# The output projection moved into the scan, with FFN weights cast in DRAM and the convolution's last tap on DVE

## What was changed

- The projection of tile f-2 is issued in step f of the scan, between the decays; only the last two tiles follow the scan. The SSD half of its input is read from the transposed tile in SBUF (its way through DRAM is gone), the retention half from DRAM. It uses the two PSUM banks of the unit projections. The residual addition on DVE, the squares and scalings on ScalarE and the roots on GpSimd go with it.
- During the scan, 56 DMAs cast 6 of 8 blocks of the first FFN weights and all of the second from float32 to bf16, DRAM to DRAM. After the scan these are loaded as bf16. Only 2 blocks of the first weights, not 4, are loaded before the scan.
- TensorE applies three taps; DVE adds the fourth in PSUM, two additions per unit, before the SiLU.
- In the state-only stretch the state matmuls stand one unit and one convolution later, and DVE scales the output weights in its second half instead of in the scan.

```diff
             def conv(g, i):
...
                 for j in range(2):
-                    for tap in range(4):
+                    for tap in range(3):
                         last = pe.matmul(bank(2 + 2 * (n % 2))[:, j * 256:(j + 1) * 256], lhsT=diag[:, (2 * i + j) * 4 + tap, :], rhs=xc[n % 3][:, j, tap:tap + 256],
-                                         start=(tap == 0), stop=(tap == 3), skip_group_check=True)
+                                         start=(tap == 0), stop=(tap == 2), skip_group_check=True)
...
+            def tap(g, i):
+
+                n = units(g) + i
+                dve.wait_ge(s("conv"), n + 1)
+                for j in range(2):
+                    b = 2 * i + j
+                    dve.scalar_tensor_tensor(out=bank(2 + 2 * (n % 2))[:, j * 256:(j + 1) * 256], in0=xc[n % 3][:, j, 3:259], scalar=cw[:, b, 3:4],
+                                             in1=bank(2 + 2 * (n % 2))[:, j * 256:(j + 1) * 256], op0=ALU.mult, op1=ALU.add).then_inc(s("tap"), 1)
+
+            def h_mid(f):
+                every_other(dve, "xo_in", f)
+                for nb in range(2):
+                    dve.wait_ge(s("wo_ps"), 2 * f + nb + 1)
+                    dve.tensor_tensor(out=xo[f % 2][:, nb * 512:(nb + 1) * 512], in0=bank((2 if f == NF - 1 else 0) + nb),
+                                      in1=xo[f % 2][:, nb * 512:(nb + 1) * 512], op=ALU.add).then_inc(s("ho"), 1)
...
                 for kc in range(16):
-                    last = pe.matmul(bank(2 * (f % 2) + nb), lhsT=yo[f % 3][:, kc, :], rhs=wO[:, kc, nb * 512:(nb + 1) * 512], start=(kc == 0), stop=(kc == 15))
+                    y = yo[f % 2][:, kc, :] if kc < 8 else ysT[f % 2][:, (kc - 8) * T:(kc - 7) * T]
+                    last = pe.matmul(bank(b), lhsT=y, rhs=wO[:, kc, nb * 512:(nb + 1) * 512], start=(kc == 0), stop=(kc == 15))
...
+                unit(g2, 3)
+                conv(g2, 2)
                 if g >= 0:
                     state_P(g)
-                unit(g2, 3)
-                conv(g2, 2)
...
                 decays(t, 0)
                 decays(t, 1)
+                if f >= 2:
+                    project_out(f - 2, 0)
+                    project_out(f - 2, 1)
                 if more:
                     unit(g + 1, 4 * j)
...
+            def w_cast(i):
+
+                if i < 24:
+                    kc, c = 2 + i // 4, (i % 4) * 1024
+                    pool.dma_start(out=w1_d[kc * T:(kc + 1) * T, c:c + 1024], in_=w_ff1[kc * T:(kc + 1) * T, c:c + 1024]).then_inc(s("w_cast"), 16)
+                else:
+                    i -= 24
+                    pool.dma_start(out=w2_d[i * T:(i + 1) * T, :], in_=w_ff2[i * T:(i + 1) * T, :]).then_inc(s("w_cast"), 16)
...
+            pool.wait_ge(s("w_cast"), 16 * 56)
+            pool.wait_ge(s("y_own_ps"), 2 * NF)
+            pool.wait_ge(s("y1g"), 2 * NF)
...
+            for i in range(6):
+                pool.dma_start(out=w1hi[:, i, :], in_=w1_d[(2 + i) * T:(3 + i) * T, :]).then_inc(s(f"w1hi_in{i}"), 16)
...
+                if f >= 2:
+                    h_mid(f - 2)
                 weigh(f, 0)
                 if f >= 1:
                     y_norm(f - 1)
                 weigh(f, 1)
                 if more and j == 0:
                     splits(g + 1)
+                if more:
+                    tap(g + 1, 4 * j)
+                    tap(g + 1, 4 * j + 1)
                 y_sum(f, 0)
+                if more:
+                    tap(g + 1, 4 * j + 2)
                 y_sum(f, 1)
...
+            y_norm(NF - 1)
+            h_mid(NF - 2)
+            for k in range(6):
+                dve.wait_ge(s(f"w1hi_in{k}"), 16)
+                rows_by(w1hi[:, k, :], 26 + k, "w1hi")
+                if k == 3:
+                    h_mid(NF - 1)
```

More of the change, by code:

```diff
@@ L124, in build_program @@
     yrT_d = nc.dram_tensor("yrT_scr", [NF * T, D], BF16, kind="Internal").ap()
-    ysT_d = nc.dram_tensor("ysT_scr", [NF * T, D], BF16, kind="Internal").ap()
+    w1_d = nc.dram_tensor("w1_scr", [D, D_FF], BF16, kind="Internal").ap()
+    w2_d = nc.dram_tensor("w2_scr", [D_FF, D], BF16, kind="Internal").ap()
     hm_d = nc.dram_tensor("hm_scr", [NF * T, D], F32, kind="Internal").ap()
@@ L170, in build_program @@
     wO = ca([T, 16, D], BF16)
-    w1lo = ca([T, 4, D_FF], BF16)
+    w1lo = ca([T, 2, D_FF], BF16)
+    A2 = ca.off
+    xo = [ca([T, D], F32) for _ in range(2)]
+    hnb = [ca([T, D], BF16) for _ in range(2)]
+    yo = [ca([T, 8, T], BF16) for _ in range(2)]
     ca = Carve(arena, W0, W1)
@@ L196, in build_program @@
     w2 = ca([T, 32, D], BF16)
[L197 to L200, removed]
+    ca = Carve(arena, W0, W1)
+    hTC = [ca([T, 8, 256], BF16) for _ in range(2)]
+    w1hi = ca([T, 6, D_FF], BF16)
+    finw = ca([T, D], F32)
+    dumpc = ca([T, D], BF16)
     rl = [ca([T, 512], BF16) for _ in range(2)]
[L202 to L205, removed]
     ca = Carve(arena, A0, A0 + 32 * KB)
@@ L208, in build_program @@
     hmC = [ca([T, D], F32) for _ in range(4)]
[L209 to L214, removed]
+    ca = Carve(arena, A2, A1)
     h2 = [ca([T, D], F32) for _ in range(2)]
@@ L253, in w1 @@
     def w1(kc):
-        return w1lo[:, kc, :] if kc < 4 else w1hi[:, kc - 4, :]
+        return w1lo[:, kc, :] if kc < 2 else w1hi[:, kc - 2, :]
     def pair(t):
@@ L444, in yo_in @@
             def yo_in(f):
[L445 to L455, removed]
@@ L456, in yo_in @@
-                sp.dma_start(out=yo[f % 3][:, 8:16, :].rearrange("p k t -> p (k t)"), in_=ysT_d[f * T:(f + 1) * T, :]).then_inc(s(f"yo_in{f % 3}"), 16)
+                if f >= 2:
+                    sp.wait_ge(s("wo_ps"), 2 * (f - 1))
+                every_other(sp, "yr_out", f)
+                sp.dma_start(out=yo[f % 2].rearrange("p k t -> p (k t)"), in_=yrT_d[f * T:(f + 1) * T, :]).then_inc(s(f"yo_in{f % 2}"), 16)
             def xo_in(f):
                 if f >= 2:
-                    sp.wait_ge(s("ho"), 2 * (f - 1))
-                else:
-                    sp.wait_ge(s("y_own_ps"), 2 * (NF - 2))
@@ L464, in xo_in, with ho_out @@
-                sp.dma_start(out=xo[f % 2][:], in_=xin[(NP + f) * T:(NP + f + 1) * T, :]).then_inc(s(f"xo_in{f % 2}"), 16)
+                    every_other(sp, "ho_out", f - 2)
+                    sp.wait_ge(s("hnb"), f - 1)
+                sp.dma_start(out=xo[f % 2][:], in_=xin[(NP + f) * T:(NP + f + 1) * T, :]).then_inc(s(f"xo_in{f % 2}"), 16)
+            def ho_out(f):
+                sp.wait_ge(s("ho"), 2 * f + 2)
+                sp.dma_start(out=hm_d[f * T:(f + 1) * T, :], in_=xo[f % 2][:]).then_inc(s(f"ho_out{f % 2}"), 16)
@@ new lines, in hb_out, with hTC_in @@
+            def hb_out(f):
+                sp.wait_ge(s("hnb"), f + 1)
+                sp.dma_start(out=hb_d[f * T:(f + 1) * T, :], in_=hnb[f % 2][:]).then_inc(s(f"hb_out{f % 2}"), 16)
+            def hTC_in(p):
+                if p >= 2:
+                    sp.wait_ge(s("u_ps"), 16 * (p - 1))
+                else:
+                    sp.wait_ge(s("y_own_ps"), 2 * NF)
+                for j in range(2):
+                    f = 2 * p + j
+                    every_other(sp, "hb_out", f)
+                    sp.dma_start_transpose(out=hTC[p % 2][:, :, j * T:(j + 1) * T], in_=hb_d[f * T:(f + 1) * T, :]).then_inc(s(f"hTC_in{p % 2}"), 16)
@@ L466, in _ @@
+            sp.wait_ge(s("proj"), blocks(NT))
+            for f in range(2):
+                xo_in(f)
+                yo_in(f)
             for f in range(NF):
@@ L468, in _ @@
                 g = pair(t)
+                if f >= 3:
+                    hb_out(f - 3)
+                    xo_in(f - 1)
                 if t + 1 < NT and slot(t) == 0:
@@ L474, in _ @@
                     x_transpose_S(t + 1)
-                if f >= 1:
-                    ys_out(f - 1)
+                if f >= 2:
+                    ho_out(f - 2)
+                    yo_in(f)
                 if f % 2 == 0 and g + 2 < NPAIR:
                     hS_in(g + 2)
-                if f >= NF - 2:
-                    yo_in(f - (NF - 2))
-                    xo_in(f - (NF - 2))
+            hb_out(NF - 3)
+            xo_in(NF - 1)
             ys_transpose(NF - 1)
[L483 to L488, removed]
-            def hb_out(f):
-                sp.wait_ge(s("hnb"), f + 1)
-                sp.dma_start(out=hb_d[f * T:(f + 1) * T, :], in_=hnb[f % 2][:]).then_inc(s(f"hb_out{f % 2}"), 16)
[L494 to L501, removed]
-                for j in range(2):
-                    f = 2 * p + j
-                    every_other(sp, "hb_out", f)
-                    sp.dma_start_transpose(out=hTC[p % 2][:, :, j * T:(j + 1) * T], in_=hb_d[f * T:(f + 1) * T, :]).then_inc(s(f"hTC_in{p % 2}"), 16)
[L507 to L517, removed]
+            ho_out(NF - 2)
+            hTC_in(0)
+            hb_out(NF - 2)
+            ho_out(NF - 1)
             hb_out(NF - 1)
@@ L645, in w_mid @@
```

(135 more changed lines are left out.)

16 lines of the change are left out of this document (2 added, 14 removed).

## The program it belongs to

```python
hn = _rmsnorm(h, norm1_w[i])
proj = (hn @ w_in[i]) * valid[None, :, None]
q, k, v, g, z, xbc, dt_raw = _split_cols(proj)
y_ret = _retention(q, k, v, g, pos, ret_norm_w[i])      # 8 heads, chunkwise-recurrent
y_ssd = _ssd(z, xbc, dt_raw, valid, conv_w[i], conv_b[i], dt_bias[i], a_log[i],
             d_skip[i], ssd_norm_w[i])                  # causal conv of 4 taps, then chunked scan
h = h + jnp.concatenate([y_ret, y_ssd], axis=-1) @ w_out[i]     # 2048 -> 1024
u = _rmsnorm(h, norm2_w[i]) @ w_ff1[i]                          # 1024 -> 4096
h = h + jnp.square(jax.nn.relu(u)) @ w_ff2[i]                   # 4096 -> 1024
...
return _rmsnorm(h, final_norm_w)[:, CHUNK:]

# inside _ssd
conv = lax.conv_general_dilated(
    xbc, conv_w[:, None, :].astype(xbc.dtype), window_strides=(1,),
    padding=[(SSD_CONV - 1, 0)], dimension_numbers=('NWC', 'WIO', 'NWC'),
    feature_group_count=SSD_CONV_DIM)
xbc = jax.nn.silu(conv + conv_b) * valid[None, :, None]
```

## Where the time went without the edit

| | before |
|---|---|
| median of 3 runs | 3098.93 us |
| profiled execution, slowest core | 3091.91 us, span 3090.4 us |
| TensorE matmul busy | 2842.1 us (92%) |
| DVE busy | 1195.0 us (39%) |
| ScalarE busy | 1231.0 us (40%) |
| GpSimd busy | 1122.6 us (36%) |
| HBM read, written | 183.15 MB, 76.02 MB |
| chain that ended last | PE 75%, DMA 10%, ACT 4%, issue 4%, DVE 4% |

### Its profile

The page is one execution under the profiler, slowest core; times in us unless marked ns, Lnnn a source line. Parts: engine busy times, 40 slices in busy tenths (PEclk is TensorE's granted clock), DMA queues, the critical chain, the costliest instruction groups (busy, mean ns, idle before and its releaser), DMA issues.

```text
span 3090.4 us, 60483 instructions; the slowest of 8 cores (3073.5 to 3090.4 us)
## 1 busy us (share of the span) xinstructions
PE 2842.1 (92%) x20403; PEld 1863.2 (60%) x20620; DVE 1195.0 (39%) x1877; ACT 1231.0 (40%) x2273; POOL 1122.6 (36%) x1438
## 2 busy tenths in 40 slices
PE   4899999999788789999999996699899999999998
PEld 2444444555477667777777772234576676766765
DVE  4344676666512212566666552012222222222221
ACT  2344334444255445677767662133222221221211
POOL 4777788888523222344444444011000000000000
PEclk9999999999899999999999998799999999999999
DMA  8955555665345443122222225998321121211210
GB/s 159 211 164 156 132 131 134 148 141 147 84 73 97 86 79 70 42 63 63 60 59 63 63 53 121 231 273 266 113 62 35 42 62 42 58 39 42 62 35 28
DMA packets 410745, 308.16 MB, mean 100 GB/s; under 512 B 333776, under 2 KB 342096, under 8 KB 410448
## 3 DMA queue, kind: packets, MB, share of 16 engines
q1 hardware_dynamic: 394320, 268.61, 33.2%
q0 software_dynamic: 16128, 35.69, 7.5%
HBM read 183.15 MB, written 76.02 MB: 84 GB/s over the span
## 4 chain that ended last, share of the span: by engine, by line
PE 75%; DMA 10%; ACT 4%; issue 4%; DVE 4%; POOL 2%; SPq 1%; DVEq 0%; ACTq 0%; POOLq 0%
PE ps L805 19%; PE ps L1156 15%; PE ps L1170 14%; PE ps L886 7%; PE ps L1010 5%; PE ps L906 5%; DMA arena<-arena 4%; PE ps L895 3%; DMA arena<-xin 2%; DMA hb_scr<-arena 2%; DVE arena L1588 1%; DMA arena<-ysT_scr 1%; PE ps L845 1%; PE ps L952 1%; DMA arena<-w_in 1%
## 5 line engine op out<-in xcount | busy, mean ns | idle before, releaser
L805 PE MATMUL ps<-arena 128*128 128x512 bf16 x3019 | 686.8, 382 | 42.1 <-DVE arena L1416 22.3
L805 PEld LDWEIGHTS ps<-arena 128*128 128x128 bf16 x3104 | 300.0, 98 | 388.6 <-issue 51.9
L571 POOL TENSOR_SCALAR st<-st 128x1 f32<-128x1 f32 (+2 forms) x193 | 44.6, 231 | 1181.4 <-ACT arena L1398 868.9
L1156 PE MATMUL ps<-arena 128*128 128x256 bf16 x4096 | 451.3, 273 | 8.2 <-DMA arena<-hb_scr 8.2
L886 PE MATMUL ps<-arena 128*128 128x256 bf16 x3680 | 448.4, 277 | 0.9
L1170 PE MATMUL ps<-arena 128*128 128x512 bf16 x2000 | 439.5, 379 | 2.5
L1156 PEld LDWEIGHTS ps<-arena 128*128 128x128 bf16 x4096 | 401.4, 98 | 59.0 <-issue 8.7
L886 PEld LDWEIGHTS ps<-arena 128*128 128x128 bf16 x3680 | 362.7, 99 | 56.7
L1170 PEld LDWEIGHTS ps<-arena 128*128 128x128 bf16 x2048 | 200.4, 98 | 238.2
L1406 ACT ACTIVATE arena<-ps 128x512 bf16<-128x512 f32 x256 | 152.8, 597 | 471.9 <-PE ps L1156 470.2
L1010 PE MATMUL ps<-arena 128*128 128x512 bf16 x1003 | 245.4, 407 | 57.9 <-DMA arena<-ysT_scr 50.8
(11 more groups left out here) (126 smaller groups left out, 3367.5 us busy)
## 6 DMA issues: line engine op xcount, KB each, us to landing
arena<-xin SPq DMA_DIRECT2D x97, 512.0 KB, 5.0
hnT_scr<-arena SPq DMA_DIRECT2D x33, 512.0 KB, 3.8
arena<-hnT_scr SPq DMA_DIRECT2D x33, 512.0 KB, 3.6
hm_scr<-arena SPq DMA_DIRECT2D x32, 512.0 KB, 8.6
arena<-hm_scr SPq DMA_DIRECT2D x32, 512.0 KB, 5.1
out<-arena SPq DMA_DIRECT2D x32, 512.0 KB, 2.6
arena<-aux SPq DMA_DIRECT2D x65, 128.0 KB, 3.1
arena<-w_in POOLq DMA_DIRECT2D x32, 256.0 KB, 14.6
```

The lines of the kernel that those rows point to most:

```text
L805: last = pe.matmul(bank(n % 3), lhsT=hnT[pair(t) % 2][:, kc, j:j + T], rhs=wR[:, kc, c0:c0 + 512], start=(kc == 0), stop=(kc == 7))
L1156: last = pe.matmul(bank(k % 4)[:, j * 256:(j + 1) * 256], lhsT=w1(kc)[:, c0:c0 + T], rhs=hTC[p % 2][:, kc, :], start=(kc == 0), stop=(kc = ...
```

## Timing with the edit

Run time went down by 1.0%.

The changed kernel takes 3064.77 us (median of 4 runs), the kernel before 3098.84 us (median of 4). The ratio is 0.990 with a 95% interval of 0.987 to 0.993: 34 us faster, clear of noise, and outside the range of 2950 to 3040 us.

The account below looks back on a forecast made before the run. The prediction took TensorE as the limit in the scan, with waits for transposed tiles before it and for DRAM tiles after. It summed 3099 - 54 - 30 - 25 + 5, about 2995 us, and forecast 2990, range 2950 to 3040 us.

Parts of the forecast that it names:

- the sum: Whole kernel: 3099 - 54 - 30 - 25 + 5, about 2995 us, from projection, convolution in two stretches, and new waits.
- The scan was to grow by 184 us: Scan, first to last decay product: 209 us of projection in, 30 of taps out, 5 of waits added.
- The stretch from there to the FFN: From the scan's last decay product to the FFN's first matmul: 303 us were to become 40.
- The step that failed: DVE in the scan: some 17 us of work per 27 us tile stays below TensorE; new waits cost 5 us.
- The rival: Scan: taps queue on DVE behind weighing and residual addition; 6 us a tile, 190 us, about 3180 us; over 2% slower: 0.05.
- A tap on DVE: Convolution: each of 460 additions on DVE takes about 0.42 us, judged by the 96x256 PSUM subtraction.
- A tap on TensorE: Convolution: TensorE loses 460 of 1840 tap matmuls at 0.13 us, 60 us in all.
- the projection would fit into the scan: Output projection: 30 of 32 tiles, 209 us of TensorE, go into the scan.
- the tap alone: State-only stretch: 30 us of tap matmuls leave TensorE, 25 counted, as state products also move under the wait for transposes.
- 6 MB of first-layer weights: After the scan: bf16 load of about 28 us at 222 GB/s, plus 1.3 scaling and roughly 10 until start: 40 us.

## Review

### Why the prediction was wrong

The direction was right and the size was not: the sum forecast 104 us less, and the profiled spans differ by 27 us (the medians by 34). The scan was to grow by 184 us and grew by 267, from 624.5 to 891.1 us. The stretch from there to the FFN was to shrink by 263 us and shrank by 245. The state-only stretch gave 49 us where 25 were forecast.

**The main cause.** The step that failed says of DVE "so it stays below TensorE. I give back 5 us for new waits": from a load of some 17 us in a tile of 27, the prediction took it that TensorE would hardly wait for DVE. In place of 5 us, TensorE waited 78.6 us ahead of the scan's convolutions, and the slow matmuls behind these waits took some 22 us more. The last tap of the convolution had become a link between TensorE and ScalarE, and in DVE's program it stood behind the previous tile's normalisation, the second weighing of scores and, in every other tile, the splits (instructions that divide sums of the step sizes into bf16 parts). With the same instructions, but the first tap ahead of the second weighing and the splits at the tile's end, the kernel took 2969 to 2977 us in place of 3065, and the scan 797.4 us in place of 891.1: 94 us for the order alone. With the scan's tap given back to TensorE the kernel took 2982 us. With the splits alone moved to the tile's end, the scan was 54 us shorter.

**How it worked.** DVE was idle about half the scan, so its load did not show it. A tap whose convolution was done at 1437.93 us ran at 1441.91; ScalarE, which waited 4.72 us for it, held the copy of a later unit behind the SiLU; GpSimd's halo copy for that unit came after that; and TensorE stood 3.36 us. The Trainium skill, "PSUM — Partial Sum Buffer", section "Engine vs sequencer instructions", says that the queues of ScalarE, VectorE and GpSimd are strict FIFO; the trace agrees with this 4 us wait of a tap whose input was ready.

**The clock took a share.** Behind the 3.36 us without work, TensorE's next five groups of matmuls took 3.17 us at a granted clock of 0.53, against 1.77 us at 1.00 in the tile before. These are close to half and full, the two levels of 1.2 and 2.4 GHz. From 1260 to 1860 us, inside the scan, the mean granted clock is 0.96, and 1.00 before the change. With the splits moved away the wait was 0.96 us, and the six matmuls right behind it took 0.82 us again, not 1.44. The Trainium skill, "TensorE: Matmul & The Clock Gate", Part 1, section "What's actually happening", gives 1.2 GHz for an idle engine and 2.4 GHz for a busy one; the trace agrees, with 0.53 behind the wait of 3.36 us and 1.00 in the tile before.

**The rival was named and priced wrongly.** The prediction gave, as the strongest way to a slower kernel, taps that stand behind the weighing in DVE's order, and the weighing behind the residual addition, at 6 us a tile and 190 us in all. The order was the cause, but the chain was in part another: the residual addition kept its place when the 94 us came back, and the splits, which the rival does not name, made 54 of them. The cost was about 100 us, some 3.3 us a tile. The error was to give it little chance because of DVE's load. A busy share says nothing about order; to follow one tile's instructions of DVE from a convolution's end to its tap would have shown 4 us of other work between the two.

**The terms that held.** With the taps early the scan grew by 172.9 us (797.4 - 624.5), where 184 were forecast for projection in, tap out and 5 us of waits. One thing helped that the sum did not count: before the change TensorE waited 18.4 us in the scan, in 31 waits, for ScalarE ahead of the decay products; with the projection between them it waits 1.5 us. A tap on DVE was put at 0.42 us; it took 0.43 (10.3 us for 24 in a stretch of the scan). A tap on TensorE was put at 0.13 us; in steady flow it takes 0.11 (six in 0.66 us), so that the scan's 240 make 26 us and not 30. That the projection would fit into the scan and the casts would not disturb it was right: with the casts moved out, the scan took 883.6 us, hardly less than the 885.7 to 891.1 with them.

**The terms that were mis-sized.** In the state-only stretch the sum credited the tap alone, 25 us, and gave the move of the state products no term of its own. The move is worth about 28 us: with the state products put back alone, the scan starts at 1231.9 us, not 1204.0. And from the scan's last decay product to the FFN's first matmul 64.6 us pass, not 40. GpSimd's timeline has the loads of the weights, and the chain of waits what came after (start, us, what):

```profile
2104.11 3.29 POOL L750 DMA_DIRECT2D arena<-w_scr  x6 [0.18 <-issue]
2108.87 7.00 POOL L753 DMA_DIRECT2D arena<-w_scr  x8
```

```profile
2113.56 2.37 SPq L451
2116.08 20.07 SPq L467
2136.25 23.16 DMA arena<-hb_scr
2159.65 20.41 PE ps L1164 x173
```

The sum counted 6 MB of first-layer weights, and the six loads were issued 9 us after the last decay product, about as forecast. But the eight loads of the second layer follow them at 2108.87 us, so that 14.7 MB of weights were on their way (14 loads of 1 MB) when the FFN's first input tiles were sent through the same DMA engines. These are transposed by DMAs issued at 2116.08, and they land at 2159.4 us, while the DMA engines are busy at 0.89 to 1.04 with 284 to 319 GB/s. No run took the second layer's loads or these transposes out of the way, so the cause of these 25 us is read from the trace alone and stays open.

### What to carry to other kernels

Work moved from the limiting engine to an idle one becomes a link in a chain, and in this kernel what it cost was set by its place in that engine's program, not by the engine's busy share. Put such a link directly behind the earliest moment at which its input is ready, and push what has a tile of slack (here the splits) to the end. Before forecasting, follow one period instruction by instruction on the receiving engine, from the producer's end to the consumer's start.

### What the runs showed that was not expected

A wait of 3.36 us costs TensorE more than itself: 1.40 us more in the matmuls behind it. All 14 waits of this kind in the scan were followed by half clock, and two of the 15 of about 2 us. So the new order on DVE brought 94 us, where the waits themselves fell by 65 us (78.6 to 13.5). Given an early place, a tap on DVE in the scan pays little: 797.4 us against 805.4 with all four on TensorE, 8 us for 240 matmuls that fill 26 us; a wait of about 1 us stays ahead of the convolution in the tile without splits.
